# A routed mixture of experts: one whole expert matrix per weight transfer, and early weights for the overflow tile

## The chip, the cores and the metric

One NeuronCore of a Trainium2 chip runs the whole program. The time is device microseconds of one launch, the median of several executions. All data is float32.

## The reference, cut to what matters

The model is one decoder layer for 320 tokens (256 of a prompt, 64 of eight samples). A token mixer comes first; what is computed after it is a mixture of 32 experts in 4 groups, of which each token uses two:

```
hid = silu(t @ w_gate[e]) * (t @ w_up[e])        # w_gate, w_up: 32 x 1024 x 512
y   = y + combine[:, e] * (hid @ w_down[e])      # w_down:       32 x 512 x 1024
...
h = h + y;  out = rmsnorm(h, norm_final_g)
```

Each of the 96 expert matrices is 2 MiB, so 201 MB of weights have to come from HBM once.

## The kernel before, in words

The kernel is written engine by engine, with semaphores set by hand. SyncE (SP) issues all large weight loads, in program order, on one queue. `ring` is a list of eight 2 MiB slots in SBUF (16 KiB in each of 128 partitions). The mixer uses slots 0 to 2 for its own weights and the space of the others for its data. The expert stage takes the slots in the order `RING` = 3, 4, 5, 6, 7, 0, 1, 2, round and round.

**Expert stage.** Experts are worked on in eight quads of four (`QUAD`, `NQ`). In a quad each expert has 32 rows of the 128 rows of the matmul output (`CAP` = 32). For each quad q the order on TensorE is: the gate product into PSUM bank 2 (`gate_up`), the shares of the quad before (`shares`, 6 matmuls, L771: the results go back to the tokens), the up product into bank 3, the gather of the tokens of the next quad (`select`, L758), four transposes of the hidden rows (L815), the down product into banks 6 and 7 (L824), and a turn of the combine weights (L764). ScalarE does silu and copies out of PSUM; VectorE multiplies (L1806), builds the one-hot matrices (L1737 to L1759), copies the gathered tokens (`xT`, L1770), and adds the shares to `h2` (L1766).

**Chunks.** A quad's weights come in 12 transfers of 2 MiB, numbered 0 to 95 over the eight quads (`chunk_slot` gives the slot). Before the change a transfer takes the same quarter of the matrix of all four experts at once: for each of the four experts and each partition a run of 1024 floats (4 KiB), the runs of one partition lying 2 MiB apart in HBM from expert to expert. TensorE waits for one chunk (`landed`), does its 8 matmuls (each shows as two instructions in the trace, so 16), and raises `used` of that slot. SP waits for `used` of the slot before it issues the transfer eight chunks later, so chunk 8 waits for chunk 0, chunk 9 for chunk 1, and so on.

**Slots at the start.** Slots 3 to 7 are free when the mixer's last projections are done, so chunks 0 to 4 come early. Chunk 5 goes to slot 0, which VectorE gives free only when the mixer's output has been added (L1682); chunks 5, 6 and 7 are issued together.

**Overflow tile.** An expert with more than 32 tokens gets an extra tile after the quads. Their number is `n_ov`; with these inputs it is 1. Its three matrices come whole, 4096 floats (16 KiB) in a row per partition, into the three slots of `OV_SLOT` (slots 3, 4 and 5, those of chunks 88, 89 and 90). SP issues them (L476) when these slots are used for the last time, and when `ov_dn` has been raised once; TensorE raises it when the last quad's shares are all added:

```
with pe.If(n_ov > 0):
    pe.wait_ge(S["added"], 6 * NQ)
    pe.sem_inc(S["ov_dn"], 1)
    with pe.Fori(0, n_ov) as j:
        pe.wait_ge(S["ov_p"], j + 1)
        select(CAP).then_inc(S["sel_done"], 1)
        pe.wait_ge(S["xT_done"], j + (NQ + 1))
        pe.wait_ge(S["ov_w"], j * 48 + 48)
```

TensorE then does gate and up (L842), transposes (L849), down (L854) and shares (L771) of the one tile, and the final norm follows.

Of the kernel before, what the change touches and what calls it, by code (L numbers as in the profile page):

```python
# [21 lines left out]
P = 128  # L22
D = 1024
KD = D // P
# [17 lines left out]
NE = NG * NE_G  # L42
DE = 512
KE = DE // P
CAP = 32
QUAD = P // CAP
NQ = NE // QUAD
# [16 lines left out]

RING = [3, 4, 5, 6, 7, 0, 1, 2]
RN = len(RING)
GC, UC, DC = KD // 2, KD // 2, KE
CHUNKS = GC + UC + DC
OV_SLOT = [RING[(CHUNKS * NQ + n) % RN] for n in range(3)]


# [101 lines left out]
def chunk_slot(q, c):  # L173

    n = CHUNKS * q + c
    return RING[n % RN], n // RN


def mixer_moe(nc, a, o):

    ctx = ExitStack()
    with ctx:
# [14 lines left out]
        ring = [part(k, UNIT) for k in (0, 16, 32, 60, 76, 92, 159, 175)]  # L197
# [54 lines left out]
        xT = part(112, KD * P, "p (k s) -> p k s", k=KD)  # L252
# [153 lines left out]
        def _(sp):  # L406
# [48 lines left out]
            sp.wait_ge(S["out_done"], 32)  # L455
            sp.wait_ge(S["o_final"], HEADS)
            for q in range(NQ):
                ex = slice(QUAD * q, QUAD * (q + 1))
                for c in range(CHUNKS):
                    s, turn = chunk_slot(q, c)  # L460
                    src, j = (wg_d, c) if c < GC else (wu_d, c - GC) if c < GC + UC else (wd_d, c - GC - UC)
                    sp.wait_ge(used[s], USED[s] + turn)
                    sp.dma_start(ring[s].rearrange("p (e n) -> p e n", e=QUAD),  # L463
                                 src[ex].rearrange("e (p k) n -> p e (k n)", p=P)[:, :, 1024 * j:1024 * (j + 1)]
                                 ).then_inc(full[s], 16)

            sp.wait_ge(S["slots"], 1)
            n_ov = sp.value_load(ovi[0:1, OVN:OVN + 1], min_val=0, max_val=OV)
# [19 lines left out]
        def _(pe):  # L488
            mm = nc.tensor.matmul
# [283 lines left out]
            def landed(q, c):  # L773
                s, turn = chunk_slot(q, c)
                pe.wait_ge(full[s], 16 * (turn + 1 + (USED[s] if s < MIX_SLOTS else 0)))
                return s

            def gate_up(q, b, first):

                for c in range(GC):  # L780
                    s = landed(q, first + c)
                    for kk_ in range(2):
                        k = 2 * c + kk_
                        for e in range(QUAD):
                            last = mm(ps[b][e * CAP:(e + 1) * CAP, :], xT[:, k, e * CAP:(e + 1) * CAP],  # L785
                                      ring[s][:, 1024 * e + DE * kk_:1024 * e + DE * (kk_ + 1)],
                                      start=k == 0, stop=k == KD - 1)
                    last.then_inc(used[s], 1)

            def shares(q):  # L790

# [2 lines left out]
                for c in range(6):  # L794
                    if SHARE_AFTER[c]:
                        pe.wait_ge(S["added"], 6 * q + SHARE_AFTER[c])
                    share(c).then_inc(S["shared"], 1)

            for q in range(NQ):

                pe.wait_ge(S["xT_done"], q + 1)
                if q:
                    pe.wait_ge(S["silu_done"], q)
                gate_up(q, 2, 0)
                if q:
                    shares(q - 1)
                    pe.wait_ge(S["hid_done"], q)
                gate_up(q, 3, GC)
                if q + 1 < NQ:
                    pe.wait_ge(S["pick_done"], q + 1)  # L810
                    select(P).then_inc(S["sel_done"], 1)

                pe.wait_ge(S["hid_done"], q + 1)
                for m in range(KE):
                    last = nc.tensor.transpose(ps[4][:, m * P:(m + 1) * P], hid[:, m * P:(m + 1) * P], ident[:, :])  # L815
                last.then_inc(S["hidT_ready"], 1)
                pe.wait_ge(S["hidT_done"], q + 1)
                if q:
                    pe.wait_ge(S["added"], 6 * q)
                for k in range(KE):  # L820
                    s = landed(q, GC + UC + k)
                    for h in range(2):
                        for e in range(QUAD):
                            last = mm(ps[6 + h][e * CAP:(e + 1) * CAP, :], hidT[:, k, e * CAP:(e + 1) * CAP],  # L824
                                      ring[s][:, D * e + 512 * h:D * e + 512 * (h + 1)], start=k == 0, stop=k == KE - 1)
                    last.then_inc(used[s], 1)

                pe.wait_ge(S["wpick_done"], q + 1)
                turn_wpick().then_inc(S["wpT_ready"], 1)
            shares(NQ - 1)  # L830
            n_ov = pe.value_load(ovi[0:1, OVN:OVN + 1], min_val=0, max_val=OV)
            with pe.If(n_ov > 0):
                pe.wait_ge(S["added"], 6 * NQ)
                pe.sem_inc(S["ov_dn"], 1)
                with pe.Fori(0, n_ov) as j:
                    pe.wait_ge(S["ov_p"], j + 1)
                    select(CAP).then_inc(S["sel_done"], 1)
                    pe.wait_ge(S["xT_done"], j + (NQ + 1))
                    pe.wait_ge(S["ov_w"], j * 48 + 48)
                    for w, name in enumerate(("ov_g", "ov_u")):  # L840
                        for k in range(KD):
                            last = mm(ps[2 + w][0:CAP, :], xT[:, k, 0:CAP], ring[OV_SLOT[w]][:, k * DE:(k + 1) * DE],  # L842
                                      start=k == 0, stop=k == KD - 1)
                        last.then_inc(S[name], 1)
                    pe.wait_ge(S["ov_wp"], j + 1)
                    turn_wpick().then_inc(S["wpT_ready"], 1)
                    pe.wait_ge(S["hid_done"], j + (NQ + 1))
                    for m in range(KE):
                        last = nc.tensor.transpose(ps[4][:, m * P:(m + 1) * P], hid[:, m * P:(m + 1) * P], ident[:, :])  # L849
                    last.then_inc(S["hidT_ready"], 1)  # L850
                    pe.wait_ge(S["hidT_done"], j + (NQ + 1))
                    for h in range(2):
                        for k in range(KE):
                            last = mm(ps[6 + h][0:CAP, :], hidT[:, k, 0:CAP],  # L854
                                      ring[OV_SLOT[2]][:, k * D + 512 * h:k * D + 512 * (h + 1)], start=k == 0, stop=k == KE - 1)
                    last.then_inc(S["ov_dn"], 1)
                    pe.wait_ge(S["wpT_done"], j + (NQ + 1))
                    pe.wait_ge(S["y_copied"], j * 2 + (2 * NQ + 2))
                    for c in range(6):
                        if SHARE_AFTER[c]:  # L860
                            pe.wait_ge(S["added"], j * 6 + (6 * NQ + SHARE_AFTER[c]))
                        share(c).then_inc(S["shared"], 1)
                    pe.wait_ge(S["added"], j * 6 + (6 * NQ + 6))
# [3 lines left out]
        def _(act):  # L867
# [242 lines left out]
            ac(gx, gx, ACT.Exp).then_inc(S["gexp"], 1)  # L1110
            ac(r1[2], r1[2], ACT.Exp).then_inc(S["gexp"], 1)
            for q in range(NQ):
                s, turn = chunk_slot(q, GC - 1)
                act.wait_ge(used[s], USED[s] + turn + 1)
                if q:
                    act.wait_ge(S["hid_done"], q)
# [148 lines left out]
        def _(dve):  # L1265
# [524 lines left out]
            for q in range(NQ):  # L1790
# [8 lines left out]
                    overflow()  # L1799
                if q:  # L1800
                    add_shares(q - 1)
                s, turn = chunk_slot(q, GC + UC - 1)
                dve.wait_ge(used[s], USED[s] + turn + 1)
                dve.wait_ge(S["silu_done"], q + 1)

# [60 lines left out]
```

## Time and profile before

| | |
|---|---|
| median of the 3 runs | 1079.79 us (1079.76 to 1081.91) |
| profiled execution, its own time | 1080.64 us |
| span of its trace | 1078.9 us |
| TensorE busy | 857.1 us (79%) |
| VectorE busy | 389.4 us (36%) |
| ScalarE busy | 157.9 us (15%) |
| mean granted TensorE clock | 0.912 |

The span runs from the first to the last instruction of the trace; 1.74 us of the profiled execution lie outside it. The trace gives the busy time of each engine, the bytes that the 16 DMA engines move, and for each wait what ended it. A chain followed back from the last instruction says what set the end.

### The profile page before, as it was taken

To read this page: it belongs to the slowest core of one execution; us is meant where nothing else is said; L and a number is where in the kernel's file an instruction comes from. 1 tells how busy PE (TensorE), PEld (TensorE's weight loads), DVE (VectorE), ACT (ScalarE), POOL (GpSimd) and SP (SyncE) were. 2 spreads that over 40 slices of the span, in tenths; PEclk is the share of its full clock that TensorE was granted. 3 is DMA by queue.
4 is the path that set the end of the run, shared out by engine and by line. 5 is a ranking of instruction groups with operands and counts; after the bars stand their busy time and mean duration, and the time that the engine had idled before them with its cause. 6 is when DMAs were issued, how large, how long until landed. Compare 5 with 4: busy or idle time off the path is not lost.

```text
span 1078.9 us, 10637 instructions
## 1 busy us (share of the span) xinstructions
PE 857.1 (79%) x4050; PEld 446.8 (41%) x4050; DVE 389.4 (36%) x1008; ACT 157.9 (15%) x245; POOL 166.0 (15%) x331
## 2 busy tenths in 40 slices
PE   4987999959989998999996765867576676764773
PEld 3653666527665665664652221313132131311421
DVE  3558886568847320113541211212021211111203
ACT  2121114342243210001300000000000000000101
POOL 1376855227412100000000000000000000000000
PEclk9988998979989999999899899989889999988777
DMA  9522231241221304339399999999999999999411
GB/s 272 174 78 78 79 118 47 100 136 43 101 90 51 137 20 162 100 134 408 150 356 409 409 409 409 409 409 409 409 409 409 409 409 410 409 410 409 193 82 49
DMA packets 100393, 261.75 MB, mean 243 GB/s; under 512 B 13444, under 2 KB 31480, under 8 KB 99960
## 3 DMA queue, kind: packets, MB, share of 16 engines
q1 hardware_dynamic: 84136, 253.04, 60.7%
q10 hardware_dynamic: 16208, 8.05, 2.7%
q8 instruction: 32, 0.52, 0.2%
q14 instruction: 17, 0.14, 0.0%
HBM read 254.90 MB, written 6.18 MB: 242 GB/s over the span
## 4 chain that ended last, share of the span: by engine, by line
PE 45%; SPq 39%; DVE 6%; DMA 5%; issue 2%; ACT 1%; POOL 0%; DVEq 0%; ACTq 0%; PEldq 0%
SPq L463 39%; PE bank L551 25%; DMA arena<-in_w_exp_down_dram 4%; PE bank L665 3%; PE bank L544 2%; PE bank L633 2%; PE bank L842 1%; PE bank L566 1%; PE bank L615 1%; PE bank L576 1%; PE bank L577 1%; PE bank L771 1%; DMA arena<-in_w_branch_a_dram 1%; PE bank L785 1%; PE bank L854 1%
## 5 line engine op out<-in xcount | busy, mean ns | idle before, releaser
L551 PE MATMUL bank<-arena 128*128 128x320 f32 x960 | 284.9, 457 | 7.1 <-DMA arena<-in_w_branch_a_dram 4.1
L785 PE MATMUL bank<-arena 128*32 128x512 f32 x1024 | 155.1, 739 | 115.9 <-DMA arena<-in_w_exp_gate_dram 66.8
L551 PEld LDWEIGHTS bank<-arena 128*128 128x128 f32 x960 | 190.3, 201 | 98.7 <-issue 28.0
L1766 DVE TENSOR_TENSOR arena<-bank,arena 128x512 f32<-128x512 f32 (+1 forms) x54 | 37.3, 691 | 245.9 <-PE bank L771 245.0
L785 PEld LDWEIGHTS bank<-arena 128*32 128x32 f32 x1024 | 31.8, 123 | 226.6 <-issue 78.3
L824 PE MATMUL bank<-arena 128*32 128x512 f32 x512 | 62.0, 622 | 25.9 <-DMA arena<-in_w_exp_down_dram 21.1
L758 PE MATMUL bank<-arena 128*128 128x128 f32 (+3 forms) x384 | 73.0, 323 | 4.1 <-DVE arena L1741 4.1
L758 PEld LDWEIGHTS bank<-arena 128*128 128x128 f32 (+1 forms) x384 | 57.7, 206 | 27.7 <-issue 9.3
L1806 DVE TENSOR_TENSOR arena<-bank,arena 128x512 f32<-128x512 f32 x8 | 8.5, 1059 | 107.6 <-issue 102.7
L771 PE MATMUL bank<-arena 128*128 128x512 f32 (+1 forms) x108 | 42.4, 609 | 2.1 <-ACT arena L1150 1.1
L824 PEld LDWEIGHTS bank<-arena 128*32 128x32 f32 x512 | 15.2, 111 | 67.3 <-DMA arena<-in_w_exp_down_dram 31.4
L1250 POOL TENSOR_TENSOR arena<-arena 128x320 f32<-128x320 f32 x16 | 17.2, 1078 | 135.0 <-DVE arena L1554 134.4
L665 PE MATMUL bank<-arena 128*128 128x512 f32 (+1 forms) x96 | 35.6, 597 | 1.4 <-DVE arena L1441 1.4
L1119 ACT COPY arena<-bank 128x512 f32<-128x512 f32 x8 | 4.7, 585 | 212.5 <-PE bank L815 212.5
L544 PE MATMUL bank<-arena 128*128 128x512 f32 x64 | 29.5, 615 | 0.3 <-PE bank L551 0.3
L566 PE MATMUL bank<-arena,btr 32*128 32x320 f32 x64 | 22.5, 473 | 8.4 <-DVEq L1544 8.1
L1770 DVE TENSOR_TENSOR arena<-bank,arena 128x512 f32<-128x512 f32 (+1 forms) x18 | 10.8, 642 | 50.0 <-PE bank L758 46.6
L1437 DVE TENSOR_TENSOR arena<-bank,arena 128x320 f32<-128x320 f32 x8 | 3.9, 492 | 68.3 <-PE bank L551 68.3
L771 PEld LDWEIGHTS bank<-arena 128*128 128x128 f32 (+1 forms) x108 | 14.7, 171 | 31.6 <-issue 21.6
L1517 DVE SCALAR_TENSOR_TENSOR arena<-arena,bank 128x128 f32<-128x128 f32 x64 | 17.9, 343 | 25.0 <-PE bank L615 22.7
L1117 ACT ACTIVATE arena<-bank 128x512 f32<-128x512 f32 x8 | 4.8, 597 | 149.1 <-PE bank L785 149.1
L665 PEld LDWEIGHTS bank<-arena 128*128 128x128 f32 (+1 forms) x96 | 14.0, 172 | 19.6 <-issue 19.6
(351 smaller groups left out, 934.1 us busy)
## 6 DMA issues: line engine op xcount, KB each, us to landing
arena<-in_w_exp_gate_dram SPq DMA_DIRECT2D x33, 2048.0 KB, 23.9
arena<-in_w_exp_up_dram SPq DMA_DIRECT2D x33, 2048.0 KB, 24.0
arena<-in_w_exp_down_dram SPq DMA_DIRECT2D x33, 2048.0 KB, 24.0
arena<-in_w_in_dram SPq DMA_DIRECT2D x13, 2048.0 KB, 8.7
out_hg_s_dram<-arena ACTq DMA_DIRECT2D x8, 512.0 KB, 3.2
arena<-in_w_glu_dram SPq DMA_DIRECT2D x2, 2048.0 KB, 7.7
arena<-in_w_branch_a_dram SPq DMA_DIRECT2D x2, 2048.0 KB, 8.8
arena<-in_w_out_dram SPq DMA_DIRECT2D x2, 2048.0 KB, 8.7
```

Source lines behind the costliest of these rows:

```text
L463: sp.dma_start(ring[s].rearrange("p (e n) -> p e n", e=QUAD), src[ex].rearrange("e (p k) n -> p e (k n)", p=P)[:, :, 1024 * j:1024 * (j + ...
L544: last = mm(bank(st), hT[:, k, t0:t0 + n], w[:, k, :], start=k == 0, stop=k == kt - 1)
L551: last = mm(bank(st, NT), w[:, k, j * P:(j + 1) * P], act[:, k, :], start=k == 0, stop=k == kt - 1)
L566: is_filled(mm(bank(key, NT), btr[j:j + 32, r, t // 4, :], uT[j:j + 32, t // 4, :], start=True, stop=True), key)
L633: last = mm(b[:, s:s + SEQ_S], stt_[h][:, q, :], qd[:, h, s:s + SEQ_S], start=False, stop=True, skip_group_check=True)
L665: last = mm(ps[b][r:r + n, :], merged[:, k, t0:t0 + n], unit_view(f"wo{c}")[:, k, :], start=k == 0, stop=k == KD - 1)
L758: last = mm(ps[k // 4][:, (k % 4) * P:(k % 4) * P + width], hn[0:n, i, k * P:(k + 1) * P], pick[0:n, i, 0:width], start=i == 0, stop=i == 2)
L771: return mm(ps[b][r:r + n, :], wpT[:, t0:t0 + n], yrow[:, c % 2, :], start=True, stop=True)
L785: last = mm(ps[b][e * CAP:(e + 1) * CAP, :], xT[:, k, e * CAP:(e + 1) * CAP], ring[s][:, 1024 * e + DE * kk_:1024 * e + DE * (kk_ + 1)], s ...
L824: last = mm(ps[6 + h][e * CAP:(e + 1) * CAP, :], hidT[:, k, e * CAP:(e + 1) * CAP], ring[s][:, D * e + 512 * h:D * e + 512 * (h + 1)], sta ...
L1517: last = STT(stt_[h][:, b, :], stt_[h][:, b, :], eblast[:, h, NCH + b:NCH + b + 1], bank(st)[:, (b % 4) * P:(b % 4 + 1) * P], ALU.mult, AL ...
L1766: TT(hv, ps[b][r:r + n, :], hv, ALU.add).then_inc(S[name], 1)
```

## The change

Every transfer but the last four of the last quad now brings one whole matrix of one expert, 16 KiB in a row per partition. A quad still has 12 transfers of 2 MiB: four gate matrices, four up matrices, four down matrices. TensorE waits for all four of a group, does the 32 matmuls in the same order as before (k outside, the four experts inside), and raises `used` of each slot at that expert's last matmul. The last quad's down matrices keep the old form (`whole` is false there). `ov_dn` is raised once at the start of the expert stage, so that SP's issue of the overflow tile's weights waits only for its three slots. The rest of the diff lets ScalarE and VectorE wait for the last chunk of a group under its new number.

```diff
-GC, UC, DC = KD // 2, KD // 2, KE
-CHUNKS = GC + UC + DC
+CHUNKS = 3 * QUAD
...
             for q in range(NQ):
-                ex = slice(QUAD * q, QUAD * (q + 1))
                 for c in range(CHUNKS):
                     s, turn = chunk_slot(q, c)
-                    src, j = (wg_d, c) if c < GC else (wu_d, c - GC) if c < GC + UC else (wd_d, c - GC - UC)
+                    src, e = (wg_d, wu_d, wd_d)[c // QUAD], c % QUAD
                     sp.wait_ge(used[s], USED[s] + turn)
-                    sp.dma_start(ring[s].rearrange("p (e n) -> p e n", e=QUAD),
-                                 src[ex].rearrange("e (p k) n -> p e (k n)", p=P)[:, :, 1024 * j:1024 * (j + 1)]
-                                 ).then_inc(full[s], 16)
+                    if q == NQ - 1 and c >= 2 * QUAD:
+
+                        sp.dma_start(ring[s].rearrange("p (e n) -> p e n", e=QUAD),
+                                     src[QUAD * q:NE].rearrange("e (p k) n -> p e (k n)", p=P)[:, :, D * e:D * (e + 1)]
+                                     ).then_inc(full[s], 16)
+                    else:
+                        sp.dma_start(ring[s], src[QUAD * q + e].rearrange("(p k) n -> p (k n)", p=P)).then_inc(full[s], 16)
...
             def gate_up(q, b, first):
 
-                for c in range(GC):
-                    s = landed(q, first + c)
-                    for kk_ in range(2):
-                        k = 2 * c + kk_
+                slots = [landed(q, first + e) for e in range(QUAD)]
+                for k in range(KD):
+                    for e, s in enumerate(slots):
+                        last = mm(ps[b][e * CAP:(e + 1) * CAP, :], xT[:, k, e * CAP:(e + 1) * CAP],
+                                  ring[s][:, DE * k:DE * (k + 1)], start=k == 0, stop=k == KD - 1)
+                        if k == KD - 1:
+                            last.then_inc(used[s], 1)
+
+            def down(q):
+
+                whole = q < NQ - 1
+                slots = [landed(q, 2 * QUAD + e) for e in range(QUAD)] if whole else []
+                for k in range(KE):
+                    if not whole:
+                        piece = landed(q, 2 * QUAD + k)
+                    for h in range(2):
                         for e in range(QUAD):
...
+            pe.sem_inc(S["ov_dn"], 1)
             for q in range(NQ):
...
-                gate_up(q, 3, GC)
+                gate_up(q, 3, QUAD)
...
             with pe.If(n_ov > 0):
                 pe.wait_ge(S["added"], 6 * NQ)
-                pe.sem_inc(S["ov_dn"], 1)
                 with pe.Fori(0, n_ov) as j:
```

What the change moves on two engines. First TensorE in the first quad: the gate product, the up product and the gather behind them. `unit_full3` is the landing of the transfer into slot 3; a row with a wait and the row with its "x" behind it belong together. Before:

```order
L785 MATMUL bank<-arena 32x512 [waits unit_full3,xT_done]
L785 MATMUL bank<-arena 32x512 x7
L785 MATMUL bank<-arena 32x512 [waits unit_full4]
L785 MATMUL bank<-arena 32x512 x7
L785 MATMUL bank<-arena 32x512 [waits unit_full5]
L785 MATMUL bank<-arena 32x512 x7
L785 MATMUL bank<-arena 32x512 [waits unit_full6]
L785 MATMUL bank<-arena 32x512 x7
L785 MATMUL bank<-arena 32x512 [waits unit_full7]
L785 MATMUL bank<-arena 32x512 x7
```

And now:

```order
L785 MATMUL bank<-arena 32x512 [waits unit_full5,unit_full4,unit_full6,unit_full3,xT_done]
L785 MATMUL bank<-arena 32x512 x31
L785 MATMUL bank<-arena 32x512 [waits unit_full1,unit_full2,unit_full0,unit_full7]
L785 MATMUL bank<-arena 32x512 x31
L760 MATMUL bank<-arena 128x128 [waits pick_done]
L760 MATMUL bank<-arena 128x128 x23
```

One wait for four transfers stands where four single waits stood; the number of matmuls is the same.

Second SP, in the last quad and behind it (slot 3 is `unit_used3`). Before:

```order
L463 DMA arena<-in_w_exp_up_dram 128x4x1024 [waits unit_used3]
L463 DMA arena<-in_w_exp_up_dram 128x4x1024 [waits unit_used4]
L463 DMA arena<-in_w_exp_up_dram 128x4x1024 [waits unit_used5]
L463 DMA arena<-in_w_exp_up_dram 128x4x1024 [waits unit_used6]
L463 DMA arena<-in_w_exp_down_dram 128x4x1024 [waits unit_used7]
L463 DMA arena<-in_w_exp_down_dram 128x4x1024 [waits unit_used0]
L463 DMA arena<-in_w_exp_down_dram 128x4x1024 [waits unit_used1]
L463 DMA arena<-in_w_exp_down_dram 128x4x1024 [waits unit_used2]
```

And now, with what follows:

```order
L467 DMA arena<-in_w_exp_up_dram 128x4096 [waits unit_used3]
L467 DMA arena<-in_w_exp_up_dram 128x4096 [waits unit_used4]
L467 DMA arena<-in_w_exp_up_dram 128x4096 [waits unit_used5]
L467 DMA arena<-in_w_exp_up_dram 128x4096 [waits unit_used6]
L463 DMA arena<-in_w_exp_down_dram 128x4x1024 [waits unit_used7]
L463 DMA arena<-in_w_exp_down_dram 128x4x1024 [waits unit_used0]
L463 DMA arena<-in_w_exp_down_dram 128x4x1024 [waits unit_used1]
L463 DMA arena<-in_w_exp_down_dram 128x4x1024 [waits unit_used2]
...
L474 UNCONDITIONAL_BRANCH [waits unit_used5,unit_used4,unit_used3]
L474 ISA
L476 ISA [waits ov_dn]
```

The transfers keep their number, size, slots and order; the runs are 4096 floats instead of 4 times 1024. The wait for `ov_dn` (L476 there, L474 before) still stands behind them, but the count it asks for is there from the start.

## Rows read from the trace of the kernel before

**Rows 1.** The page: busy shares and rates in 40 slices of 27 us.

```profile
PE   4987999959989998999996765867576676764773
DMA  9522231241221304339399999999999999999411
GB/s 272 174 78 78 79 118 47 100 136 43 101 90 51 137 20 162 100 134 408 150 356 409 409 409 409 409 409 409 409 409 409 409 409 410 409 410 409 193 82 49
```

**Rows 2.** The page: the chain that ended last, by engine and line.

```profile
PE 45%; SPq 39%; DVE 6%; DMA 5%; issue 2%; ACT 1%; POOL 0%; DVEq 0%; ACTq 0%; PEldq 0%
```

**Rows 3.** TensorE's waits, 545 to 1079 us: total us, times, longest.

```profile
PE bank L785 <- DMA arena<-in_w_exp_gate_dram: 66.8, 27, 3.2
PE bank L785 <- DMA arena<-in_w_exp_up_dram: 47.5, 20, 4.4
```

**Rows 4.** SP's DMA queue in order of time, 430 to 640 us (start, us).

```profile
547.58 5.52 SPq L463 DMA_DIRECT2D arena<-in_w_exp_down_dram  x4
```

**Rows 5.** TensorE in order of time, first two quads (start, us, idle before).

```profile
545.59 13.94 PE L785 MATMUL bank<-arena 128*32 128x512 f32 x128 [1.46 <-DVE arena L1770]
559.46 8.52 PE L758 MATMUL bank<-arena 128*128 128x128 f32 x48
...
569.25 7.07 PE L824 MATMUL bank<-arena 128*32 128x512 f32 x64 [0.68 <-ACT arena L1119]
...
581.81 3.60 PE L785 MATMUL bank<-arena 128*32 128x512 f32 x16 [3.06 <-DMA arena<-in_w_exp_gate_dram]
586.92 1.92 PE L785 MATMUL bank<-arena 128*32 128x512 f32 x16 [1.51 <-DMA arena<-in_w_exp_gate_dram]
592.03 3.61 PE L785 MATMUL bank<-arena 128*32 128x512 f32 x16 [3.19 <-DMA arena<-in_w_exp_gate_dram]
595.57 4.71 PE L771 MATMUL bank<-arena 128*128 128x512 f32 x12
```

**Rows 6.** Stretches: busy us of PE, PEld, DVE, ACT, POOL; PEclk, DMA share, GB/s.

```profile
485.00:510.00 25.00, 23.57 (x77) 9.90 (x77) 6.89 (x27) 3.08 (x6) 0.00 (x0) 1.00 1.03 409
...
547.00:548.00 1.00, 1.00 (x16) 0.29 (x12) 0.93 (x5) 0.00 (x0) 0.00 (x0) 1.00 0.00 0
...
550.00:1000.00 450.00, 310.02 (x1953) 108.60 (x1949) 78.74 (x185) 19.28 (x37) 0.00 (x0) 0.91 1.02 409
```

**Rows 7.** DMA queue 600 to 900 us: packets, MB, share of 16 engines.

```profile
q1 hardware_dynamic: 30855, 122.54, 102.3%
```

**Rows 8.** DMA queue and issues 1013 to 1034 us; last figure us to landing.

```profile
q1 hardware_dynamic: 432, 6.29, 74.2%
...
arena<-in_w_exp_gate_dram SPq DMA_DIRECT2D x1, 2048.0 KB, 9.3
arena<-in_w_exp_up_dram SPq DMA_DIRECT2D x1, 2048.0 KB, 13.7
arena<-in_w_exp_down_dram SPq DMA_DIRECT2D x1, 2048.0 KB, 18.1
```

**Rows 9.** All engines in order of time, 1000 to 1079 us.

```profile
1003.00 1.93 PE L824 MATMUL bank<-arena 128*32 128x512 f32 x16 [1.57 <-DMA arena<-in_w_exp_down_dram]
...
1013.59 0.36 SPq L476 DMA_DIRECT2D arena<-in_w_exp_gate_dram  x1
1014.05 0.37 SPq L476 DMA_DIRECT2D arena<-in_w_exp_up_dram  x1
1014.52 0.38 SPq L476 DMA_DIRECT2D arena<-in_w_exp_down_dram  x1
...
1015.25 12.47 PE L758 MATMUL bank<-arena 128*128 128x32 f32 x48 [4.10 <-DVE arena L1741]
...
1027.76 0.49 DVE L1770 TENSOR_TENSOR arena<-bank,arena 128x128 f32<-128x128 f32 x2 [10.48 <-PE bank L758]
...
1032.68 15.45 PE L842 MATMUL bank<-arena 128*32 128x512 f32 x32 [4.96 <-DMA arena<-in_w_exp_down_dram]
```

**Rows 10.** A stretch of the overflow tile's gather, columns as in rows 6.

```profile
1016.00:1029.00 13.00, 11.72 (x46) 10.62 (x45) 1.70 (x8) 0.00 (x0) 0.00 (x0) 0.50 1.00 426
```

More of the change, by code:

```diff
@@ L778, in gate_up @@
             def gate_up(q, b, first):
-                for c in range(GC):
-                    s = landed(q, first + c)
-                    for kk_ in range(2):
-                        k = 2 * c + kk_
-                        for e in range(QUAD):
[L785 to L788, printed above, removed]
+                slots = [landed(q, first + e) for e in range(QUAD)]
[12 more added lines that the diff above has]
+                    for h in range(2):
+                        for e in range(QUAD):
+                            w = ring[slots[e]][:, D * k:D * (k + 1)] if whole else ring[piece][:, D * e:D * (e + 1)]
+                            last = mm(ps[6 + h][e * CAP:(e + 1) * CAP, :], hidT[:, k, e * CAP:(e + 1) * CAP],
+                                      w[:, 512 * h:512 * (h + 1)], start=k == 0, stop=k == KE - 1)
+                            if whole and h == 1 and k == KE - 1:
+                                last.then_inc(used[slots[e]], 1)
+                    if not whole:
+                        last.then_inc(used[piece], 1)
             def shares(q):
@@ L819, in _ @@
                     pe.wait_ge(S["added"], 6 * q)
[L820 to L826, printed above, removed]
+                down(q)
                 pe.wait_ge(S["wpick_done"], q + 1)
@@ L1112, in _ @@
             for q in range(NQ):
-                s, turn = chunk_slot(q, GC - 1)
+                s, turn = chunk_slot(q, QUAD - 1)
                 act.wait_ge(used[s], USED[s] + turn + 1)
@@ L1801, in _ @@
                     add_shares(q - 1)
-                s, turn = chunk_slot(q, GC + UC - 1)
+                s, turn = chunk_slot(q, 2 * QUAD - 1)
                 dve.wait_ge(used[s], USED[s] + turn + 1)
```

## The prediction, made before the changed kernel ran

> **What bounds the kernel now.** I read the 40 slices of the page first. From the 21st slice on (540 us) the rate of the DMA engines stands at 409 to 410 GB/s, while TensorE is busy 6 or 7 tenths [rows 1]. The chain of work that ended last says the same: 39% of the span is SP's queue, issuing weight loads [rows 2]. TensorE's waits in this stage are waits for weights, 66.8 and 47.5 us at the gate and up products [rows 3]. So the expert stage is a stream of transfers, and its end is set by three things: when the stream starts for good, how long each transfer takes, and what stands behind the last one. The change touches all three.
>
> The pace: chunk 13 (second of the second quad) starts its matmuls at 581.81, chunk 95, the last, at 1003.00 [rows 5, 9]. That is 421.19 us for 82 chunks, 5.136 us each.
>
> **The length of the runs (gain).** The old transfers move 4 KiB runs: 122.54 MB in 30855 packets is 3.97 KB each [rows 7]. The trace already holds three transfers of exactly the new form, those of the overflow tile: 6.29 MB in 432 packets, 14.6 KB each [rows 8]. The three were issued at 1013.59, 1014.05 and 1014.52 [rows 9] and landed 9.3, 13.7 and 18.1 us later [rows 8], so at 1022.89, 1027.75 and 1032.62: 4.87 us apart. The rate beside them was 426 GB/s over 13 us at a DMA share of 1.00 [rows 10], the old form has 409 at 1.02 [rows 6]. Both say that the engines are as busy as before and move more. I take 4.87 us. The bounds: 5.136 (nothing gained) and 4.84 (if the later part of the burst is the true pace). A burst of three is short, so the upper side is the wider one. From chunk 9 to chunk 91 there are 83 steps in the new form: 83 x (5.136 - 4.87) = 22.1 us gained. The last four chunks keep the old pace.
>
> The Trainium skill (DMA: Bandwidth & Descriptors, Rules for kernel authors) asks for 128 partitions and at least 1 MiB per DMA and, in its Specifications, for runs of at least 512 B; by that both forms are already at line rate and the run length is worth nothing. The same page (Where 436 GB/s comes from) puts the HBM side at some 358 GB/s per core and the ceiling of the ports at 435; the trace's 409 and 426 pass the first and stay under the second.
>
> **The late restart (loss).** Here the order of release bites. Chunks 0 to 4 are in early, 5 to 7 are issued together, and by 547 the DMA engines stand at 0 GB/s [rows 6]: they have nothing more to do until slot 3 is free. Before, slot 3 is free after the first 16 matmul instructions, which start at 545.59; SP issues chunk 8 at 547.58 [rows 4, 5]. Now slot 3 holds expert 0 of the whole gate product, and is free after instruction 58 of 64 (k = 7, expert 0). 128 instructions took 13.94 us [rows 5], 0.109 us each, so chunk 8 goes out 42 x 0.109 = 4.6 us later, at 552.1. The first transfer into an idle queue lands later too: chunk 8 lands 581.81 - 5 x 5.136 = 556.1, 8.55 us after its issue, against 9.3 us for the new form [rows 8]; 0.75 us more. Bounds of this small term: 0 and 2. Check of the whole: 552.1 + 9.3 + 83 x 4.87 + 4 x 5.136 = 986.2 us for the last chunk, against 1003.0: **16.8 us** earlier.
>
> **Do the batches let the stream run dry again?** Slots now come free four at a time, at the end of a burst. Let T be the landing of a gate group. The bursts: 64 instructions take 7.07 us at the full clock [rows 5]. After a wait for weights the first 16 take 3.6 instead of 1.9 us, and the work right behind is at full pace again [rows 5], so 8.9 us for a burst that starts cold. Gate is done at T + 8.9, shares (4.71) at T + 13.6. Up lands at T + 4 x 4.87 = T + 19.5 and is done at T + 28.4. The gather (8.52), transposes and copy (about 1.4) end at T + 38.3; down lands at T + 39.0 and is done by T + 46.1 to 47.9. For no gap a transfer must be issued about 3.5 us before the one ahead of it has landed (the 0 GB/s stretch and the issue at 547.58 show what a miss costs). Down wants gate's slots by T + 16: they are free at T + 8.9. The next gate wants up's slots by T + 35.5: free at T + 28.4. The next up wants down's slots by T + 54.9: free at T + 47.9. Each has about 7 us to spare, so I cost this at nothing. In the first quad gate and up follow each other without a wait, and the same sums leave more.
>
> **The overflow tile (gain).** SP's wait for `ov_dn` is met from the start, so the three overflow transfers go out when up's slots of the last quad are free. Up of the last quad lands about 20.5 us before the last chunk, and its burst takes at most 8.9 us, so they queue behind the four down chunks and land 3 x 4.87 = 14.6 us after the last of these, with 2 us for latency 16.6. What is late next is the gather of this tile: the last matmuls of the quads start at 1003.00, the shares are added, one-hot matrices built, and the gather runs from 1015.25 for 12.47 us; its copy is done at 1027.76 + 0.49 = 1028.25, that is 25.3 us after 1003.00 [rows 9]. 16.6 is less than 25.3, so the weights stop mattering, with 8.7 us to spare, and L842 starts at the copy's end instead of at 1032.68: **4.4 us** earlier. The gather runs at clock 0.50 [rows 10], so the tile's first matmuls will be slow as before; if they are not, there is a little more: at the 0.39 us of L771's twelve [rows 5] L842's 32 would take 12.6 against 15.45 [rows 9], which bounds it at 2.9. Everything behind is untouched.
>
> The other edits (new numbers in the waits of ScalarE and VectorE, four raises of `used` in a group instead of four single ones) add no wait: silu and the product need the whole bank as before.
>
> **Sum.** 16.8 + 4.4 = 21.2 us. The profiled execution took 1080.64, so 1059.4 for one like it; the median is 0.85 us lower: **1058.6 us**, span about 1057.7.
>
> **Rivals.**
> 1. *The runs bring nothing when sustained* (10 in 100). For it: the new pace is known from 6 MB only, and from a stretch in which TensorE did no streaming of weights; against it: the old form ran at 409 both early and late in the program [rows 6], so the state of the rest seems not to matter. Then the stream restarts 4.6 us late and ends at 1007.6; the gather's copy ends at 1032.9, the weights land by 1007.6 + 15.4 + 2 = 1025, and L842 starts at 1032.9 against 1032.68. **1080.0 us**, no change: the early overflow weights just pay for the late restart. The skill's rule named above says this.
> 2. *The pace holds in part*, at about 5.0 us (12 in 100): 83 x 0.13 = 10.8 us less gain, **1069.4**.
> 3. *TensorE becomes the bound through its clock* (5 in 100). It now idles in fewer, longer pieces (some 6 us ahead of up, 10 us ahead of gate). If its bursts stay at the lower of the two clocks (1.2 GHz) to their end, up takes 4 x 3.6 = 14.4, the gather 17, transposes and copy 2, down 14.4: 47.8 us from up's landing to the slots' release, where 8 x 4.87 - 3.5 = 35.5 are there. 12.3 us late, 7 times, is 86 us: about **1145**, slower. It decides against the change from 3.0 us late per quad, that is from 38.5 us for this stretch, where the rows give 26 to 28. Against it: in the old trace the work right behind a cold 16 is always at full pace [rows 5]. The Trainium skill (TensorE: Matmul & The Clock Gate, Loop structure matters more than you think) warns of waits for DMA between matmuls that bring the clock back to half, and asks for the whole contraction in one piece after the wait; the new loop has fewer such waits, but longer ones.
> 4. *Small holes at the handovers*, 1 to 2 us per quad (8 in 100): 7 to 14 us, **1066 to 1073**.
>
> The forecast itself has 65 in 100, with a range of its own of 1052 to 1063: 4.84 us per chunk would give 2.5 less, a warm tile up to 2.9 less, no extra latency 0.8 less; 4.92 would give 4.2 more. The range for 8 in 10 reaches from there into rivals 2 and 4: 1052 to 1070. What a measurement here can tell from no change is 0.2%, some 2 us. Faster by more: the forecast, rivals 2 and 4, and a tenth of rival 1, 0.87; within it 0.08; slower 0.05.
>
> **What the changed profile would show.** The rate from 560 to 960 us should stand near 431 GB/s (2 MiB in 4.87 us), in packets of some 16 KB, and drop to 409 only for the last four chunks; 409 throughout is rival 1. SP should issue chunk 8 near 552. The DMA rate should show no zeros between 560 and 980; if it does, look at which group's slots came late. TensorE's bursts of 64 should take 7 to 9 us; 14 is rival 3. The three overflow transfers should be issued near 971 and L842 should wait for VectorE's copy, at about 1011.5, not for a DMA. I am wrong above all if the burst of three overflow transfers is no measure of a sustained stream.

## The result, and the profile after

The changed kernel takes 1061.72 us (median of 4 runs, 1060.26 to 1063.96) against 1079.78 us: a ratio of 0.9832, interval 0.9808 to 0.9856. In a second set of runs, on another occasion, it took 1063.8 us (6 runs, 1061.42 to 1066.97), against 1078.46 us, ratio 0.987, interval 0.9841 to 0.9899. So it is 1.3 to 1.7% faster. Forecast were 1058.6 us and faster. The forecast's own range, 1052 to 1063, held the first median; the second lies 0.8 us above it, inside the range for 8 in 10 (1052 to 1070). All ratios here are to the kernel before in the same set, and leave out one execution, of e2, that took 1133.38 us at a granted clock of 0.787.

The page of the changed kernel, busy shares and rates in 40 slices of 26.5 us, beside [rows 1]:

```profile
PE   4987999959999998999996486757577595756793
PEclk9998998989989999999988787878889788888877
DMA  8522231341232214339369999999999999999601
GB/s 264 190 81 79 80 120 30 120 139 41 80 92 78 101 59 165 85 101 412 124 279 432 428 426 429 427 427 428 428 427 427 429 428 427 427 429 412 293 0 50
```

The rate has risen from 409 to some 428 GB/s and no slice between falls. The DMA queue from 560 to 960 us (packets, MB, share of 16 engines) has 14.6 KB per packet, as the overflow tile had before [rows 8], at a share of 100.4% instead of 102.3% [rows 7]:

```profile
q1 hardware_dynamic: 11728, 170.87, 100.4%
```

The start of the expert stage. SP's queue (start, us) and TensorE (start, us, idle before), beside [rows 4, 5]:

```profile
547.76 2.07 SPq L467 DMA_DIRECT2D arena<-in_w_exp_down_dram  x4
554.63 2.72 SPq L467 DMA_DIRECT2D arena<-in_w_exp_gate_dram  x4
```

```profile
540.68 13.94 PE L785 MATMUL bank<-arena 128*32 128x512 f32 x128 [1.46 <-DVE arena L1781]
554.55 8.52 PE L760 MATMUL bank<-arena 128*128 128x128 f32 x48
563.00 0.66 PE L833 MATMUL bank<-ident,arena 128*128 128x128 f32 x4
571.15 9.69 PE L800 MATMUL bank<-arena 128*32 128x512 f32 x64 [7.49 <-DMA arena<-in_w_exp_down_dram]
...
590.72 8.44 PE L785 MATMUL bank<-arena 128*32 128x512 f32 x64 [9.31 <-DMA arena<-in_w_exp_gate_dram]
...
610.40 8.84 PE L785 MATMUL bank<-arena 128*32 128x512 f32 x64 [6.59 <-DMA arena<-in_w_exp_up_dram]
...
630.20 8.77 PE L800 MATMUL bank<-arena 128*32 128x512 f32 x64 [1.92 <-DMA arena<-in_w_exp_down_dram]
```

Chunk 8 goes out 7.08 us after the first gate matmul, where it was 1.99. Nearly every later burst starts on the landing of its group's last transfer, some 19.7 us after the one before, and a burst takes 7.1 to 9.9 us.

The end: the last quad, the overflow weights' issue, and the overflow tile, beside [rows 9].

```profile
945.38 8.61 PE L785 MATMUL bank<-arena 128*32 128x512 f32 x64 [11.92 <-DMA arena<-in_w_exp_gate_dram]
964.97 9.05 PE L785 MATMUL bank<-arena 128*32 128x512 f32 x64 [6.34 <-DMA arena<-in_w_exp_up_dram]
```

```profile
975.18 0.36 SPq L478 DMA_DIRECT2D arena<-in_w_exp_gate_dram  x1
...
985.33 2.97 PE L800 MATMUL bank<-arena 128*32 128x512 f32 x16 [3.19 <-DMA arena<-in_w_exp_down_dram]
...
998.61 11.67 PE L760 MATMUL bank<-arena 128*128 128x32 f32 x48 [4.09 <-DVE arena L1752]
1010.32 0.49 DVE L1781 TENSOR_TENSOR arena<-bank,arena 128x128 f32<-128x128 f32 x2 [9.69 <-PE bank L760]
1010.94 16.81 PE L853 MATMUL bank<-arena 128*32 128x512 f32 x32 [0.66 <-DVE arena L1781]
```

The overflow matmuls (L853) now wait for VectorE's copy, not for a DMA. The overflow weights were issued at 975.18 and were in long before.

Where the time between the two profiled executions went (spans 1078.9 and 1058.5):

| stretch | before | after | difference |
|---|---|---|---|
| start to first gate matmul (mixer) | 545.59 | 540.68 | -4.9 |
| first gate matmul to last down chunk's matmuls | 457.41 | 444.65 | -12.8 |
| from there to the first overflow matmul | 29.68 | 25.61 | -4.1 |
| from there to the end | 46.22 | 47.56 | +1.3 |

(The last down chunk's row is taken at the start of its matmuls.) The first row is no work of the change. In twelve profiles of this study the expert stage starts between 540.5 and 545.9 us, with no relation to the edit, and both profiles of the changed kernel happened to lie at the low end. Without it the change is worth 15.5 us here, which lies between what the medians give (18.1 and 14.7 us). From here on stretches are compared from the first gate matmul on; that stage repeats within 0.2 us (444.65, 444.56 and, in e1, 444.45).

### The profile page after: what moved, and what is told of

Same layout as the page of the kernel before. It is cut to its first block, busy times and chain, and to the rows that moved or that the text cites. A ratio compares the mean times of both kernels' runs of the same rounds, so it can differ in the third digit from the quotient of the medians.

```text
span 1058.5 us, 10674 instructions
## 1 busy us (share of the span) xinstructions
PE 843.7 (80%) x4050; PEld 454.4 (43%) x4050; DVE 388.3 (37%) x1008; ACT 157.8 (15%) x245; POOL 167.8 (16%) x331
## 4 chain that ended last, share of the span: by engine, by line
PE 56%; DMA 31%; DVE 7%; SPq 2%; issue 2%; ACT 2%; POOL 0%; DVEq 0%; ACTq 0%; PEldq 0%
PE bank L553 25%; DMA arena<-in_w_exp_gate_dram 11%; DMA arena<-in_w_exp_down_dram 11%; DMA arena<-in_w_exp_up_dram 8%; PE bank L785 7%; PE bank L667 3%; PE bank L800 3%; PE bank L546 2%; PE bank L853 2%; PE bank L568 1%; PE bank L635 1%; PE bank L617 1%; SPq L467 1%; PE bank L760 1%; PE bank L578 1%
## 5 line engine op out<-in xcount | busy, mean ns | idle before, releaser
L785 PE MATMUL bank<-arena 128*32 128x512 f32 x1024 | 141.2, 714 | 119.9 <-DMA arena<-in_w_exp_gate_dram 76.4
L785 PEld LDWEIGHTS bank<-arena 128*32 128x32 f32 x1024 | 39.2, 129 | 215.6 <-issue 213.9
L800 PE MATMUL bank<-arena 128*32 128x512 f32 x512 | 65.6, 668 | 20.7 <-DMA arena<-in_w_exp_down_dram 19.3
L800 PEld LDWEIGHTS bank<-arena 128*32 128x32 f32 x512 | 19.5, 120 | 60.6 <-issue 51.3
L773 PE MATMUL bank<-arena 128*128 128x512 f32 (+1 forms) x108 | 42.4, 609 | 1.7 <-ACT arena L1161 1.1
L1261 POOL TENSOR_TENSOR arena<-arena 128x320 f32<-128x320 f32 x16 | 17.3, 1079 | 127.9 <-DVE arena L1565 127.0
L773 PEld LDWEIGHTS bank<-arena 128*128 128x128 f32 (+1 forms) x108 | 14.7, 171 | 28.4 <-issue 18.8
```

What stands on the lines that cost most here:

```text
L773: return mm(ps[b][r:r + n, :], wpT[:, t0:t0 + n], yrow[:, c % 2, :], start=True, stop=True)
L1261: link(gp.tensor_tensor(pt1, gr[:, s, :], sinT[:, tt, :], ALU.mult))
```

## The experiments

### e0: the changed kernel once more

No edit.

> The changed kernel once more, to see how far its time and the mixer ahead of the expert stage vary from run to run. Theory A (the gain is the pace of long runs, less a late restart, plus early overflow weights): median 1060 to 1063 us; from the first gate matmul to the last down matmuls 444.7 us within 0.5, since only the mixer varies. Theory B (the gain came from a lucky mixer, 4.9 us shorter in the profiled execution of after): the time moves back to 1065 or more, and the expert stage varies too.

Measured: 1063.8 us; the stage took 985.27 - 540.71 = 444.56 us. Theory A on the stage. The time was 0.8 us above its bounds: the profiled execution took 1061.42 with the short mixer, and other runs reached 1066.97. From the last down matmuls to the first overflow matmul it took 27.97 us instead of 25.61: the shares ran slowly (6.28 us for the twelve of L773 instead of 4.71, at a granted clock of 0.76 instead of 1.00), and so did the gather (12.50 us instead of 11.67, at 0.50 instead of 0.53). So that part of the tail moves by some 2 us with the clock.

```profile
985.27 2.92 PE L800 MATMUL bank<-arena 128*32 128x512 f32 x16 [3.18 <-DMA arena<-in_w_exp_down_dram]
989.69 6.28 PE L773 MATMUL bank<-arena 128*128 128x512 f32 x12 [0.59 <-ACT arena L1136]
```

### e1: overflow weights late again

```diff
-            pe.sem_inc(S["ov_dn"], 1)
             for q in range(NQ):
...
                 pe.wait_ge(S["added"], 6 * NQ)
+                pe.sem_inc(S["ov_dn"], 1)
```

> The changed kernel with the raise of ov_dn put back behind the last quad's shares, so the overflow weights are issued late as before; all else is the change. Theory A: the first overflow matmul starts 29.7 us after the last down matmuls instead of 25.6, so 4.1 us are lost there; the matmuls behind it take 15.45 instead of 16.81 us because they start after a pause, so 1.4 us come back; in sum 2.7 us slower than the changed kernel, about 1064.4. Theory B (the weights queued behind the last down chunks also hold these back): the last down matmuls start earlier here, and the loss is under 1 us.

Measured: 1066.38 us (1064.41 to 1066.97) against 1063.8 of e0 in the same set, 2.6 us slower: theory A by its sum. The runs of the two overlap (lowest 1064.41 here, highest 1066.97 there), so it is the wait in the trace that carries this. TensorE:

```profile
989.18 1.92 PE L800 MATMUL bank<-arena 128*32 128x512 f32 x16 [2.89 <-DMA arena<-in_w_exp_down_dram]
...
1017.23 15.94 PE L853 MATMUL bank<-arena 128*32 128x512 f32 x32 [3.30 <-DMA arena<-in_w_exp_down_dram]
```

L853 waits 3.3 us, where with early weights it waits 0.66 us for VectorE's copy, so the late weights cost 2.6 us here. It starts 28.05 us after the last down matmuls; not 29.7, because the first of the three transfers landed 7.7 us after its issue where it took 9.3 in the kernel before. The last down chunks do not come earlier (the stage is 989.18 - 544.73 = 444.45 us), so theory B falls.

### e2: the kernel before with early overflow weights only

```diff
+            pe.sem_inc(S["ov_dn"], 1)
             for q in range(NQ):
...
                 pe.wait_ge(S["added"], 6 * NQ)
-                pe.sem_inc(S["ov_dn"], 1)
```

> The kernel before with only the early raise of ov_dn. Theory A: weights land 17 us after the last down chunk, the gather's copy is done at 25.6, so the overflow matmuls start 25.6 instead of 29.7 us after the last down matmuls; 1.4 us of it go back in slower first matmuls; 2.7 us faster than before, about 1077. Rival: if the early weights are worth nothing by themselves (another wait takes their place), 1079.8.

Measured: 1074.67 us (12 runs) against 1078.46, ratio 0.9965, interval 0.9944 to 0.9986. Faster, as theory A said. The stage is the old one (1002.91 - 545.46 = 457.45 us), and the overflow matmuls start 25.27 us behind (the view ends at 1036 us, so the last row shows 14 of their 32 instructions):

```profile
1002.91 1.92 PE L825 MATMUL bank<-arena 128*32 128x512 f32 x16 [1.92 <-DMA arena<-in_w_exp_down_dram]
1015.17 12.35 PE L758 MATMUL bank<-arena 128*128 128x32 f32 x48 [4.10 <-DVE arena L1741]
1028.18 8.29 PE L842 MATMUL bank<-arena 128*32 128x512 f32 x14 [0.66 <-DVE arena L1770]
```

That is 4.41 us earlier than before, to a tenth what the prediction had for this step; the expectation of this run had 4.1. From the last down matmuls to the end it saves 75.90 - 72.09 = 3.8 us, where 2.7 were expected.

### e3: the first quad's gate in the old form

```diff
+SLICED = {(0, 0), (NQ - 1, 2)}
...
-                    if q == NQ - 1 and c >= 2 * QUAD:
+                    if (q, c // QUAD) in SLICED:
...
+                if (q, first // QUAD) in SLICED:
+                    for k in range(KD):
+                        if k % 2 == 0:
+                            s = landed(q, first + k // 2)
+                        for e in range(QUAD):
...
+                        if k % 2:
+                            last.then_inc(used[s], 1)
+                    return
```

> The changed kernel, but the gate matrices of the first quad come and are freed in the old form, a quarter of all four experts at a time. Theory A (late restart): chunk 8 is issued 2.0 us after the first gate matmul instead of 7.1, and everything behind moves up by 5 us, less 0.5 for the slower landing; 4.6 us faster than the changed kernel, about 1057. Theory B (the late restart costs nothing, because the stream waits later for TensorE anyway): same time as the changed kernel, and a hole in the DMA rate that appears later.

Measured: 1059.09 us (1056.95 to 1060.24), ratio 0.9817, interval 0.9789 to 0.9846. That is 4.7 us faster than the changed kernel in the same set (1063.8), and the slowest run here, 1060.24, is faster than the fastest of e0, 1061.42. SP's queue, and TensorE at the start and the end of the stage:

```profile
546.74 5.48 SPq L468 DMA_DIRECT2D arena<-in_w_exp_down_dram  x4
558.71 2.60 SPq L468 DMA_DIRECT2D arena<-in_w_exp_gate_dram  x4
```

```profile
544.76 7.07 PE L789 MATMUL bank<-arena 128*32 128x512 f32 x64 [1.46 <-DVE arena L1793]
...
984.44 3.33 PE L812 MATMUL bank<-arena 128*32 128x512 f32 x16 [3.13 <-DMA arena<-in_w_exp_down_dram]
```

Its first gate matmul starts at 544.76, so chunk 8 goes out 1.98 us behind it, and the stage takes 984.44 - 544.76 = 439.68 us, 4.9 less than 444.6. The late restart was real, was paid once, and nothing later took it back. This is the fastest kernel of the study that computes the reference's result.

### e4 and e5: whole matrices in shorter runs

```diff
-                        sp.dma_start(ring[s], src[QUAD * q + e].rearrange("(p k) n -> p (k n)", p=P)).then_inc(full[s], 16)
+                        sp.dma_start(ring[s].rearrange("p (j m) -> p j m", m=1024),
+                                     src[QUAD * q + e].rearrange("r n -> (r n)").rearrange(
+                                         "(j p m) -> p j m", p=P, m=1024)).then_inc(full[s], 16)
```

e5 has 2048 for 1024. Both compute the quads' products with rows of the weights that don't belong to the rows of the tokens; the amount of work is the same.

> The changed kernel with the same transfers of one whole matrix into the same slots, but read in 4 KiB runs (partition p takes the runs p, p + 128, p + 256, p + 384 of the matrix), so the rows of a matrix meet other rows of the tokens and the outputs differ; the work is the same. Theory A (the pace goes by the length of a run): back to 5.13 us per transfer and 409 GB/s; stage 80 x 0.21 = 17 us longer than the changed kernel's 444.6, so 461 to 462, total 1079 to 1081. Theory B (the pace came from reading one matrix at a time instead of four that lie 2 MiB apart): 428 GB/s stays, total 1063.

> As the run with 4 KiB runs, but 8 KiB runs (partition p takes runs p and p + 128); the outputs differ in the same way. Theory A with a fixed cost per run: per DMA engine 32 runs of 4 KiB take 5.136 us, 8 of 16 KiB take 4.92, so a run costs 9.0 ns plus 36.99 ns per KiB (0.1480 us per 4 KiB would be wrong; 151.5 ns it is), and 16 runs of 8 KiB take 4.99 us: 420 GB/s, total about 1069. Theory B: 428 GB/s as with whole rows. Theory C (a threshold above 8 KiB): 409 GB/s.

(In the second, 36.99 ns per KiB is a slip: 151.5 ns per 4 KiB are 37.9 ns per KiB. Its estimate is 16 runs at 9.0 ns plus 303 ns, 4.99 us.) Measured: e4 1083.21 us (ratio 1.0044, interval 1.0027 to 1.006), e5 1067.52 us (ratio 0.989, interval 0.9868 to 0.9913). The stretch from 560 to 940 us (busy us of PE, PEld, DVE, ACT, POOL; PEclk, DMA share, GB/s) and the DMA queue in it; e4 first:

```profile
560.00:940.00 380.00, 251.38 (x1580) 102.66 (x1579) 64.38 (x152) 15.52 (x30) 0.00 (x0) 0.82 1.03 409
```

```profile
q1 hardware_dynamic: 39097, 155.31, 102.3%
```

e5:

```profile
560.00:940.00 380.00, 256.91 (x1634) 105.65 (x1638) 64.29 (x148) 16.11 (x31) 0.00 (x0) 0.83 1.01 421
```

```profile
q1 hardware_dynamic: 20729, 159.81, 101.0%
```

The changed kernel in the same stretch:

```profile
560.00:940.00 380.00, 256.50 (x1643) 104.39 (x1643) 63.65 (x146) 17.50 (x34) 0.00 (x0) 0.83 1.01 428
```

The rate is 409, 421 and 428 GB/s for runs of 4, 8 and 16 KiB, with the same slots, matrices, order and releases. The stages take 1007.54 - 544.59 = 462.95, 993.87 - 543.20 = 450.67 and 444.6 us. From chunk 11's burst to chunk 91's a transfer takes 5.136 us in e4 and 4.988 in e5, as expected. So it is the length of the run, and not that one matrix is read instead of four that lie apart: theory A in both. How the runs lie does not show either: in e4 the runs of neighbouring partitions follow each other in HBM, in the kernel before they lie 16 KiB apart, and both take 5.136 us. A fixed cost per run fits all three within 0.2%. e4's stage is 1 us and its time 2 us above what was expected; its chunk 11 was used 31.7 us after the first gate matmul, 1.2 us later than in the changed kernel. And e4 is slower than the kernel before, though it moves the same bytes at the same rate with early overflow weights: there the late release of the batches costs and nothing pays for it.

### e6: the last quad's down matrices whole too

The diff is against the code of e3; the first quad's gate is whole here as well, as in the changed kernel.

```diff
-SLICED = {(0, 0), (NQ - 1, 2)}
+SLICED = set()
```

> The changed kernel with the last quad's down matrices whole as well, so that all 96 transfers have one form. By the pace the last chunk lands 4 x 0.21 = 0.85 us earlier; but all 64 down instructions then stand behind the last landing (7.1 us, 8.9 if they start slow) where 16 stood (1.9 to 3): down ends 4.5 to 5.5 us later. Theory A: about 4.5 us slower than the changed kernel, 1067. Rival (the later work of that quad hides it, or its full-clock start repays it): same.

Measured: 1070.57 us (1069.43 to 1070.88), ratio 0.9922, interval 0.9905 to 0.9938: 7 to 9 us slower than the changed kernel's medians. Its last burst:

```profile
989.71 9.77 PE L812 MATMUL bank<-arena 128*32 128x512 f32 x64 [8.30 <-DMA arena<-in_w_exp_down_dram]
```

It ends at 999.48, 453.6 us after the first gate matmul (545.86), where the changed kernel's ends at 988.3, 447.6 us after; so 6.0 us of it are shown, a little more than expected, since the whole burst starts slow. The rest of the 10.7 us between the two spans is the later start of the stage (5.2 us); what stands behind the last down matmuls took 0.5 us less. The old form in the last group earns its place.

### e7: most quad matmuls left out

```diff
-                for k in range(KD):
+                for k in (0, KD - 1):
...
-                for k in range(KE):
+                for k in ((0, KE - 1) if whole else range(KE)):
```

> The changed kernel with 6 of the 8 contraction steps of gate and up and 2 of the 4 of down left out (except in the last quad's down), so its outputs differ and TensorE reads a quarter to a half of what lands. Question: the pace, forecast 4.87 and measured 4.92 us. Theory A (4.92 is the pace of the DMA engines alone): still 428 GB/s in the middle of the stage. Theory B (TensorE's reads of SBUF slow the writes): 431 GB/s or more. As slot 3 is freed after 10 of 16 instructions instead of 58 of 64, chunk 8 goes out about 1.3 us after the first gate matmul instead of 7.1, and by theory A the stage is 5 to 6 us shorter for that alone.

Measured, one run of 1053.67 us:

```profile
560.00:940.00 380.00, 181.18 (x829) 80.00 (x833) 60.71 (x137) 16.92 (x33) 0.00 (x0) 0.68 1.01 428
```

With TensorE busy for 181 instead of 256 us the rate is 428 all the same: theory A. TensorE's reads do not set the pace in the stream. Chunk 8 went out 1.93 us after the first gate matmul (542.42; expected 1.3), 5.2 us earlier than in the changed kernel, and the stage is 978.55 - 540.49 = 438.06 us, 6.5 us shorter where 5 to 6 were expected.

### e8 and e9: gate and up products twice, and three times

```diff
-                for k in range(KD):
+                for t in range(2 * KD):
+                    k = t % KD
...
-                        if k == KD - 1:
+                        if t == 2 * KD - 1:
```

> The changed kernel with every gate and up product of the quads done twice (the second pass starts the sum anew, so outputs stay the same): a burst has 128 instructions and takes 16.0 us after a wait instead of 8.9. It asks how near the batch release stands to starving the stream. Theory A (about 7 us to spare at each handover): the extra 7.1 us just use it up; 426 to 428 GB/s between 600 and 940 us, no zeros in the DMA rate there, and only the first quad pays: chunk 8 goes out 14 us after the first gate matmul instead of 7.1, so the stage is 444.6 + 7 = 452 us. Theory B (TensorE's lateness already costs in the changed kernel, and makes 4.92 of 4.87 us): every quad gets 7 us or more longer, stage about 495 us or more.

> As the run with the products twice, but three times: a burst of 192 instructions, 23.1 us after a wait. Theory A: 7 us past the spare time at two handovers per quad. If the queue runs dry, the next group lands its own 4 transfers in 23 us after its issue, so gate, issued when up ends, lands 46 us after up's landing instead of 39; holes of several us in the DMA rate at each handover, a mean of 340 to 380 GB/s, and 11 to 15 us more per quad: stage 530 to 560 us. If the rate stays at 428, the spare time is much larger than my sum.

Measured: 1077.36 and 1173.63 us, one run each. The stretch from 600 to 940 us, e8 and then e9:

```profile
600.00:940.00 340.00, 294.22 (x2230) 112.63 (x2222) 59.46 (x135) 13.53 (x26) 0.00 (x0) 0.93 0.99 418
```

```profile
600.00:940.00 340.00, 306.54 (x2435) 109.71 (x2431) 45.72 (x102) 12.35 (x24) 0.00 (x0) 0.95 0.85 354
```

With bursts 7 us longer the stream is 418 GB/s: not 427, so theory A's spare time is about a microsecond or two too generous at its tightest handover, and not theory B's loss either (its last down matmuls are done 464 us after the first gate matmul, against 447.6; of these 16.6 us 6.9 are the later restart, 7.7 the slower stream up to the last up product, some 1.1 per quad, and 2.0 the longer up burst behind it). The DMA rate from 600 to 760 us, in 40 slices of 4 us, shows where:

```profile
GB/s 446 414 438 352 360 426 426 438 422 428 430 430 434 418 438 414 438 422 397 412 426 430 422 426 430 430 434 418 438 422 430 426 430 320 365 422 434 434 418 430
```

The dips near 614, 674 and 734 us stand where down's transfers wait for the gate burst: one handover per quad. With bursts 14 us longer (e9) the stream runs dry at two handovers per quad: in its rate from 610 to 690 us, in slices of 2 us, one hole stands near 632, where down's transfers wait for the gate burst (SP issues them at 635.12), and one near 658, where the next gate's wait for the up burst (660.50).

```profile
GB/s 434 418 426 442 426 410 442 442 410 90 8 0 0 238 442 418 434 434 426 426 418 442 418 115 0 123 262 406 442 451 401 442 451 418 401 459 451 393 434 451
```

The stage of e9 is some 109 us longer. So the changed kernel's batches leave about 6 us to spare (an estimate: bursts 7 us longer cost 1.1), and its own stream never ran dry.

## Why the prediction was right, and which term was mis-sized

**Direction and mechanism.** The stream of weights sets the end, longer runs speed it up, the restart in the first quad is late, and the overflow weights arrive early: each was shown by itself (e4 and e5, e3, e2).

**The pace.** Forecast 4.87 us per transfer from a burst of three. Chunk 11 is used at 571.15 and chunk 91 at 964.97: 4.923 us. This is the term that was mis-sized: 83 steps x 0.053 = 4.4 us less gain. The rate of 426 GB/s in [rows 10] was the better measure (4.92 us by it); the spacing of two landings, rounded to a tenth of a microsecond, was the worse one, and it was the one taken. In the trace's unrounded landing times the three land 4.90 and 4.87 us apart, 4.886 on average. The usual step in the stream of the changed kernel is hardly longer, 4.893 us (the bursts at 571.15 and 590.72 are four of them apart), but seven of the 80 steps take 5.0 to 5.6 us, and with these the mean is 4.923. So the burst did show the usual step; it was too short to show the late ones, and what makes those late stays open. It is not that TensorE reads more: with few matmuls, in e7, the usual step is 4.894 us and the mean 4.914. The lower bound of 4.84 in the prediction comes out of no row; the steps worked out there are 4.86 and 4.87. The rule of the Trainium skill (DMA: Bandwidth & Descriptors, Specifications and Rules for kernel authors: line rate from 512 B runs on, at least 1 MiB per DMA), by which rival 1 had the run length worth nothing, is not what these runs show: all three forms are 2 MiB transfers with runs above 512 B, and they differ by 4.6% from 4 to 16 KiB. The ceiling of 435 GB/s for the ports, which the Trainium skill gives under Where 436 GB/s comes from on that page, is not passed by any of them in the long stretches.

**The restart.** Forecast 4.6 us later, measured 7.08 - 1.99 = 5.1, and 4.9 by e3. The release of expert 0's slot was put at instruction 58 of 64; the issue followed the end of the whole burst (64 x 0.109 = 7.0). The first landing cost 8.6 us (23.39 us from issue to chunk 11, less 3 x 4.92) instead of 9.3. Together these two nearly cancel. Both this 8.6 and the prediction's 8.55 for the kernel before are worked out from mean steps: chunk 8 itself landed 7.8 us after its issue now and 7.4 before, and later steps were longer.

**The stage.** Forecast -16.8, measured -12.8: 4.4 for the pace, 0.5 for the restart, less 0.7 for the landing and 0.2 for the last four chunks (5.09 instead of 5.14 each).

**The batches.** Costed at nothing, and nothing it was: 428 GB/s without a hole. The sum gave 7 us to spare; e8 shows it was about 6.

**The overflow tile.** Forecast 4.4 us, measured 4.1 at the start of its matmuls, 4.4 in e2. Part came back: L853 took 16.81 us instead of 15.45. I had allowed only for this term to turn out better. In e0 it took 15.66 us, so the price is that of the clock and not the edit's. The 4.1 us had luck in it too: in e0 the overflow matmuls start only 29.68 - 27.97 = 1.7 us sooner than before, and the wait in e1 puts the worth of early weights at 2.6 us. The prediction took the path from the last down matmuls to the gather's end as fixed, 25.3 us; it took 25.6 and 28.0. The overflow weights were issued at 975.18 and not near 971; the prediction's own sum (up's last transfer in at 965.6, its burst 7.1 to 8.9 us) gives 973 to 975.

**The clock (rival 3).** The mean granted clock fell from 0.912 to 0.885 and bursts behind a long wait start slow (9.69 us for 64 instructions behind 7.49 us idle, 7.07 without a long wait). The Trainium skill warns of this (TensorE: Matmul & The Clock Gate, Loop structure matters more than you think), and the trace agrees. But a burst of 64 took 7.1 to 9.9 us and never 14.4, and all of it but the last 16 instructions (2.97 us instead of 1.93) lay in the spare time. Gate, up and down together were busy for 206.8 us instead of 217.1: one slow start in 64 instructions is cheaper than one in every second 16, which is what the old kernel had [rows 5].

**The total.** The forecast was made against one profiled execution and lies 3.1 us under the median. The profiled spans alone (20.4 us apart against a forecast of 21.2) make it look better than it was: 4.9 us of them are the mixer's, which is luck, and the steps themselves gave 15.5. The chances for faster add up to 0.86, not 0.87 (0.65 + 0.12 + 0.08 + 0.01).

## What to carry to other kernels

In a stage bound by a stream of large loads, read the GB/s at a DMA share of 1.00 for each run length that the trace holds: one odd transfer elsewhere in the kernel can be the measurement you need, but take its rate and not the spacing of rounded landings, and allow for late steps that a short burst does not show. Longer runs per partition often mean whole tensors per transfer, and so releases in batches; count the first release after start and the last work behind the last landing, and keep the fine-grained form at just these two places (here worth 5 and 6 us). Compare stretches between landmarks, not spans, when the code ahead of the edit varies from run to run.

## What the runs showed of the hardware

- The 16 DMA engines at a share of 1.00 to 1.03 moved 409 GB/s in 4 KiB runs, 421 in 8 KiB, 428 in 16 KiB. By the mean steps of 5.136 and 4.923 us that is 160.5 ns per 4 KiB run and 615 ns per 16 KiB run on one engine, so about 9 ns per run beside the bytes (an estimate).
- A first transfer into an idle queue landed between 7.7 and 9.3 us after its issue, for the same 2 MiB form.
- The raise of `used` at the last matmul of expert 0, instruction 58 of 64, came hardly ahead of the burst's end: SP's issue stood at 7.08 us, where 58 instructions end at 6.3 and 64 at 7.0. In the old form the issue stood at 1.99, 0.25 us behind the end of its 16 instructions.
- The overflow gather (48 instructions of 128x32) ran at a granted clock of 0.50 in eleven profiles and 0.53 in the twelfth, and took 11.7 to 12.5 us; beside the overflow matmuls it is the longest piece of the tail now.
